# Routing, expert 0's sample products and the last expert's output tiles in another order

## The edit

In routing, TensorE's small products of tiles 5, 6 and 7 move to other places among the sixteen products of tile 8, and ScalarE's copies and exponentials of these tiles follow in the new order. In expert 0, the sample's w1/w3 products stand between the two w2 halves of the prompt, and their transposes inside the second half; VectorE's part moves in the same way. In the last expert, the closing work on the prompt's tiles starts one step earlier (j = 3) and takes more of each step; GpSimd copies the sample's scatter indices ahead of it; `centred` of the first sample tile goes before the second `chosen_half`.

```diff
--- before.py
+++ after.py
@@ -296,6 +296,7 @@
 
         Y_LOADS = ((0,), (1,), (2, 3), (4, 5), (6, 7), (8, 9))
         nth_last = lambda i: i if i < PT else i + 1
+        nth_var = lambda i: i if i <= PT else i + 1
 
 
         mod2_by_feature, mod2_rows_turned = sems("mod2_by_feature mod2_rows_turned")
@@ -814,10 +815,10 @@
                     pool.indirect_dma_start(out=dst, out_offset=None, in_=h2_rows,
                                             in_offset=bass.IndirectOffsetOnAxis(ap=idx[:, 0:1], axis=0)).then_inc(rows_gathered, 16)
 
-            def scatter(e, first=False, last=False):
+            def scatter(e, first=False):
                 for idx, kept, ready, added, src, dst in (
                         (add_idx_s, idx_q, out_s_ready, out_s_added, out_s, y_rows.rearrange("t (q n) -> (t q) n", n=QW)),
-                        (add_idx_p, idx_p, out_p_ready, out_p_added, out_p, y_rows))[:1 if last else 2]:
+                        (add_idx_p, idx_p, out_p_ready, out_p_added, out_p, y_rows)):
                     if not first:
                         pool.wait_ge(added, 16 * e)
                         carrier()
@@ -848,25 +849,27 @@
                 own.leave(NE - 3)
 
             def last_power(i):
-                pool.wait_ge(var3_ready, nth_last(i) + 1)
+                pool.wait_ge(var3_ready, nth_var(i) + 1)
                 rstd = last_cols(i)[:, 3:4]
                 pool.tensor_tensor(rstd, rstd, half[:, 0:1], ALU.pow).then_inc(rstd3_ready, 1)
 
             indexed(NE - 1, ((add_idx_p[:, :], idx_p),), out_p_added, 16 * (NE - 1))
             pool.indirect_dma_start(out=chosen_in, out_offset=None, in_=y_rows,
                                     in_offset=bass.IndirectOffsetOnAxis(ap=add_idx_p[:, 0:1], axis=0)).then_inc(chosen_rows_in, 16)
-            for i in range(4):
+            indexed(NE - 1, ((add_idx_s[:, :], idx_q),), out_s_added, 16 * (NE - 1))
+            for i in range(PT - 1):
                 last_power(i)
-            scatter(NE - 1, last=True)
-            for i in range(4, PT):
-                last_power(i)
-            power2(var3_ready, rstd3_ready, ln_cols(2, 1), PT + 1)
+            pool.wait_ge(out_s_ready, NE)
+            pool.indirect_dma_start(out=y_rows.rearrange("t (q n) -> (t q) n", n=QW), out_offset=bass.IndirectOffsetOnAxis(ap=add_idx_s[:, 0:1], axis=0),
+                                    in_=out_s, in_offset=None, compute_op=ALU.add).then_inc(out_s_added, 16)
+            last_power(PT - 1)
+            last_power(PT)
+            power2(var3_ready, rstd3_ready, ln_cols(2, 1), PT + 2)
             pool.wait_ge(out_stored, 16 * PT)
             pool.wait_ge(last_ready, PT + 1)
             pool.indirect_dma_start(out=out, out_offset=bass.IndirectOffsetOnAxis(ap=add_idx_p[:, 0:1], axis=0),
                                     in_=out_p, in_offset=None).then_inc(chosen_rows_stored, 16)
-            for i in range(PT, TILES):
-                last_power(i)
+            last_power(PT + 1)
 
         @block.scalar
         def _(act):
@@ -1059,15 +1062,23 @@
             act.activation(m_tile[0], merged[:, :, 0:P], ACT.Copy).then_inc(first_merged_tile_taken, 1)
             act.wait_ge(affT_filled, 1)
             route("x1", 0)
-            for t in range(PT):
+            for t in range(PT - 2):
                 route("h", t)
                 if t:
                     route("exp", t - 1)
-                if t + 1 < PT:
-                    route("x1", t + 1)
+                route("x1", t + 1)
                 route("part", t)
                 if t:
                     route("aff", t - 1)
+            route("h", PT - 2)
+            route("exp", PT - 3)
+            route("part", PT - 2)
+            route("x1", PT - 1)
+            route("aff", PT - 3)
+            route("exp", PT - 2)
+            route("h", PT - 1)
+            route("aff", PT - 2)
+            route("part", PT - 1)
             route("exp", PT - 1)
             route("aff", PT - 1)
             act.wait_ge(h2_ready, PT)
@@ -1130,15 +1141,17 @@
 
             for j in range(KD):
                 silu_of(NE - 1, j, CAP)
-                if j == 4:
+                if j == 3:
                     summed(0)
                     summed(1)
-                elif j > 4:
-                    squared(j - 5)
-                    summed(j - 3)
-            for i in range(5, PT):
-                squared(i - 2)
-                summed(i)
+                elif j > 3 and j % 2 == 0:
+                    squared(3 * j // 2 - 6)
+                    summed(3 * j // 2 - 4)
+                    squared(3 * j // 2 - 5)
+                elif j > 3:
+                    summed((3 * j - 9) // 2)
+                    squared((3 * j - 11) // 2)
+                    summed((3 * j - 7) // 2)
             squared(PT - 2)
             squared(PT - 1)
             for i in range(PT, TILES):
@@ -1791,13 +1804,15 @@
             dve.tensor_scalar(idx_q[:, :], top_ranks[:, 1, 64:64 + NE], 4.0, quarter[:, 0:1], ALU.mult, ALU.add).then_inc(sample_choice_ready, 1)
             dve.tensor_copy(idx_s[:, :], top_ranks[0:CAP_S, 1, 64:64 + NE]).then_inc(sample_choice_ready, 1)
             dve.wait_ge(last_rows_in, 80)
-            prompt_out(0, 1)
-
-            xs_copied(0)
-            dve.wait_ge(sample_silu_done, 1)
-            dve.tensor_tensor(silu_s, silu_s, abs_ps[:, 1, :], ALU.mult).then_inc(sample_g_ready, 1)
-            dve.wait_ge(sample_g_turned, 1)
-            dve.tensor_copy(gT[:, :, CAP_P:CAP].rearrange("p (q c) n -> p c q n", c=2), gs_ps).then_inc(sample_gT_ready, 1)
+
+            def sample_g():
+                xs_copied(0)
+                dve.wait_ge(sample_silu_done, 1)
+                dve.tensor_tensor(silu_s, silu_s, abs_ps[:, 1, :], ALU.mult).then_inc(sample_g_ready, 1)
+                dve.wait_ge(sample_g_turned, 1)
+                dve.tensor_copy(gT[:, :, CAP_P:CAP].rearrange("p (q c) n -> p c q n", c=2), gs_ps).then_inc(sample_gT_ready, 1)
+
+            prompt_out(0, 1, sample_g)
             dve.wait_ge(sample_choice_ready, 1)
             sample_out(0, 3)
             xs_copied(1)
@@ -1819,7 +1834,7 @@
                                          op0=ALU.add, op1=ALU.mult).then_inc(y_centred, 1)
 
             def finished(i):
-                dve.wait_ge(rstd3_ready, nth_last(i) + 1)
+                dve.wait_ge(rstd3_ready, nth_var(i) + 1)
                 dve.wait_ge(y_centred, i + 1)
                 y = y_in[i]
                 dve.scalar_tensor_tensor(out=y, in0=y, scalar=last_cols(i)[:, 3:4], in1=ln2b_b,
@@ -1839,30 +1854,42 @@
                 own.settle()
                 own.did(dve.bn_stats(bn2[:, 6 * h:6 * h + 6], out_p[:, cols]))
 
-            def step(i):
-                centred(i)
-                if i:
-                    finished(i - 1)
-                if i + 2 < PT:
-                    mean(i + 2)
-
             for j in range(KD):
                 gated_silu(NE - 1, j, CAP)
-                if j == 4:
+                if j == 3:
                     mean(0)
                     mean(1)
-                elif j > 4:
-                    step(j - 5)
-            step(3)
+                elif j == 4:
+                    centred(0)
+                    mean(2)
+                    centred(1)
+                elif j == 5:
+                    finished(0)
+                    mean(3)
+                    centred(2)
+                    finished(1)
+                    mean(4)
+                elif j == 6:
+                    centred(3)
+                    finished(2)
+                    mean(5)
+                    centred(4)
+                elif j == 7:
+                    finished(3)
+                    mean(6)
+                    centred(5)
+                    finished(4)
+                    mean(7)
+            centred(6)
             sample_out(NE - 1, 3 * NE - 2)
-            step(4)
-            step(5)
+            finished(5)
+            centred(7)
+            finished(6)
+            finished(7)
             chosen_half(0)
-            step(6)
-            step(7)
-            finished(PT - 1)
-            mean(PT)
-            mean(PT + 1)
+            for i in range(PT, TILES):
+                mean(i)
+            centred(PT)
             chosen_half(1)
             own.settle()
             own.did(dve.tensor_copy(carry[:, 0:1], half[:, 0:1]))
@@ -1871,10 +1898,9 @@
             own.settle()
             dve.tensor_scalar(cols[:, 7:8], cols[:, 1:2], LN_EPS, None, ALU.add).then_inc(var3_ready, 1)
             centre(out_p, out_p, cols, ln2g_b)
-            dve.wait_ge(rstd3_ready, PT + 1)
+            dve.wait_ge(rstd3_ready, PT + 2)
             spread(out_p, cols, ln2b_b, last_ready)
-            for i in range(PT, TILES):
-                centred(i)
+            centred(PT + 1)
             for i in range(PT, TILES):
                 finished(i)
 
@@ -2206,10 +2232,10 @@
 
             turn_h(0, PT - 2)
             rows_out(PROMPT_PAIRS, 0, at={
```

(50 more changed lines are left out.)

## What the kernel has to compute

```python
y = merged @ w_o
x = LN(ALPHA * x + g1 * y, ln1_g, ln1_b)
h = LN(x) * (1 + sc2) + sh2
aff = softmax(h @ r_w + r_b)                # 16 experts
gate, idx = top_k(aff.T, cap)               # per expert: its cap best tokens
xg = h[idx]
out = (silu(xg @ w1) * (xg @ w3)) @ w2 * gate
y = zeros.at[idx].add(out)                  # scatter-add over all experts
x = LN(ALPHA * x + g2 * y, ln2_g, ln2_b)
```

## The kernel as it stood

| | before |
|---|---|
| median of 3 runs | 2632.63 us (2632.36 to 2634.59) |
| the profiled execution | 2635.66 us, span 2633.8 us |
| mean granted TensorE clock | 0.982 |
| TensorE busy (PE) | 2522.8 us, 96% of the span |
| VectorE, ScalarE, GpSimd busy | 1030.0, 453.8 and 382.8 us |
| share of the chain that ended last | PE 89%, DVE 3%, POOL 2%, ACT 2%, DMA 2% |

### Its profile

The page is one execution under the profiler, slowest core; times in us unless marked ns, Lnnn a source line. Parts: engine busy times, 40 slices in busy tenths (PEclk is TensorE's granted clock), DMA queues, the critical chain, the costliest instruction groups (busy, mean ns, idle before and its releaser), DMA issues.

```text
span 2633.8 us, 33353 instructions
## 1 busy us (share of the span) xinstructions
PE 2522.8 (96%) x13536; PEld 1809.4 (69%) x13536; DVE 1030.0 (39%) x1885; ACT 453.8 (17%) x840; POOL 382.8 (15%) x481
## 2 busy tenths in 40 slices
PE   7999999999999999999999999579999999999995
PEld 3555666677777777777767744267788878888784
DVE  2566776422354534553454467750000000000005
ACT  1234776100111100011011111120000000000003
POOL 1334443000000000000130012011111111111113
PEclk8999999999999999999999999889999999999998
DMA  7003113101011011110111062519877787677774
GB/s 267 24 16 96 34 49 113 41 25 40 16 48 40 25 32 32 40 49 24 32 40 32 33 224 96 194 59 316 278 261 242 244 277 269 234 274 249 271 255 174
DMA packets 217200, 333.71 MB, mean 127 GB/s; under 512 B 7040, under 2 KB 97440, under 8 KB 217104
## 3 DMA queue, kind: packets, MB, share of 16 engines
q1 hardware_dynamic: 208912, 309.88, 34.4%
q0 software_dynamic: 8192, 22.49, 3.3%
HBM read 306.10 MB, written 26.25 MB: 126 GB/s over the span
## 4 chain that ended last, share of the span: by engine, by line
PE 89%; DVE 3%; POOL 2%; ACT 2%; DMA 2%; issue 1%; SPq 1%; DVEq 0%; POOLq 0%; ACTq 0%
PE PS L2057 39%; PE PS L2245 21%; PE PS L2259 8%; PE PS L1966 6%; PE PS L2150 5%; PE PS L2252 2%; PE PS L2008 2%; POOL RT L681 2%; ACT RT L909 2%; PE PS L1935 1%; DMA R<-in_w_in_dram 1%; PE PS L2018 1%; PE PS L2227 1%; PE PS L1893 1%; DMA R<-in_e_w_dram 1%
## 5 line engine op out<-in xcount | busy, mean ns | idle before, releaser
L2245 PE MATMUL PS<-RQ,R 128*128 128x160 f32 (+1 forms) x3072 | 426.5, 299 | 3.6 <-DMA R<-in_e_w_dram 3.6
L2245 PEld LDWEIGHTS PS<-RQ,R 128*128 128x128 f32 x3072 | 418.9, 191 | 4.3 <-DMA R<-in_e_w_dram 3.9
L2057 PE MATMUL PS<-R,RW 128*128 128x320 f32 x1040 | 286.7, 432 | 0.0
L2057 PE MATMUL PS<-RQ,RT 128*128 128x320 f32 x1040 | 285.2, 432 | 0.0
L2057 PEld LDWEIGHTS PS<-R,RW 128*128 128x128 f32 x1040 | 197.2, 190 | 81.7 <-issue 0.2
L2057 PEld LDWEIGHTS PS<-RQ,RT 128*128 128x128 f32 x1040 | 197.2, 190 | 81.7 <-issue 0.2
L1723 DVE TENSOR_TENSOR RQ<-RQ,PS 128x160 f32<-128x160 f32 (+1 forms) x128 | 40.8, 319 | 495.1 <-ACT RQ L1082 495.1
L2259 PE MATMUL PS<-R,RQ 128*128 128x512 f32 x512 | 224.0, 595 | 0.5 <-DVE RQ L1723 0.5
L665 POOL TENSOR_TENSOR carried<-half 128x1 f32<-128x1 f32 x156 | 55.3, 354 | 933.7 <-DVE RQ L1729 495.0
L1966 PE MATMUL PS<-R,RW 128*128 128x512 f32 (+1 forms) x480 | 177.3, 527 | 2.7 <-DMA R<-in_w_in_dram 2.7
L2259 PEld LDWEIGHTS PS<-R,RQ 128*128 128x128 f32 x512 | 96.0, 190 | 121.5 <-issue 121.5
(11 more groups left out here) (330 smaller groups left out, 2881.9 us busy)
## 6 DMA issues: line engine op xcount, KB each, us to landing
R<-in_e_w_dram SPq DMA_DIRECT2D x80, 2048.0 KB, 10.6
RV<-in_e_w_dram SPq DMA_DIRECT2D x16, 2048.0 KB, 7.8
RW<-in_w_in_dram SPq DMA_DIRECT2D x39, 512.0 KB, 4.0
R<-in_w_ada_dram SPq DMA_DIRECT2D x16, 1024.0 KB, 5.3
RT<-in_w_in_dram SPq DMA_DIRECT2D x13, 512.0 KB, 5.3
RT<-in_p_all_dram SPq DMA_DIRECT2D x24, 256.0 KB, 3.3
RY<-in_x_dram SPq DMA_DIRECT2D x10, 512.0 KB, 3.3
y_rows<-RW SPq DMA_DIRECT2D x10, 512.0 KB, 2.6
```

What stands on the lines that cost most here:

```text
L2057: last = pe.matmul(dst[:, h, :], a[:, k, :], b[:, k, HN * h:HN * h + HN], start=k == 0, stop=k == depth - 1)
L2245: last = pe.matmul(ab_ps[j % 2][:, m, 0:n], w_half[c][:, k, (j % 4) * P:(j % 4 + 1) * P], xgT[:, k, 0:n], start=k == 0, stop=k == KD - 1)
```

## Expected

The prediction took the kernel to be bound by TensorE, 96% of the span busy, except at three seams. Its terms summed as 9 + 6 + 4 = 19 us, so 2613.5 us, range 2608 to 2621.

## Timing with the edit

New time over old: 0.9918, so faster.

The changed kernel takes 2611.38 us (median of four runs, 2610.60 to 2612.78) beside 2632.90 us before (the three runs above and one more): 0.9918 of it, 95% interval 0.9901 to 0.9935, that is 21.5 us less. Its profiled execution took 2610.60 us, with a span of 2608.8 us; TensorE's busy time fell from 2522.8 to 2517.0 us and its mean granted clock rose from 0.982 to 0.986.

What follows compares the result with a forecast made beforehand.

Steps and rivals of the forecast that it cites:

- three seams: Routing, expert 0 to 1 and the tail, the exceptions to TensorE being the limit: 9, 6 and 4 us to gain.
- Routing: forecast 9 us: Before expert 0's sort: tile 8's output-projection products fill TensorE's 7.66 us wait, sort starts near 1669.5, about 9 us off.
- one step of it: Routing: VectorE's tile chain sets the pace, tile 7's rows ready at about 1662, the sort starting near 1669.5.
- From expert 0 to 1: forecast 6 us: Expert 1's weight loads start about 6.6 us sooner; 4.7 us plus half of 3.3 us, together about 6 us.
- not 4.7: Expert 0 to 1: with loads about 6.6 us sooner, TensorE's own work becomes the limit, which leaves 4.7 us.
- half of 3.3: Expert 1: 240 products take 35.91 us against 32.6 at later experts' pace; half the 3.3 us expected back.
- the caution about this term: Expert 1's slow products: only half of 3.3 us expected back, and only if the pause causes them.
- Tail: forecast 4 us: Copied indices and earlier tiles bring the sample scatter 3 us, the fetch 4 to 5 us forward; about 4 us remain.
- The strongest case against: Denser VectorE and ScalarE tile work stalls last expert, sample gather lands late, routing gains nothing: about 2638 us.

## Looking back

### Why the prediction was right, and where its terms were off

Forecast were 2613.5 us and 19 us less, from three seams where TensorE is not what limits the time; measured were 2611.4 us and 21.5 us less. The cause is as forecast: three waits that lay on the path to the end are gone, one ahead of the sort, one for expert 1's weights, one for the sample's rows in the tail. In the traces the stretches with these waits are 9.03, 8.45 and 7.01 us shorter. With each part of the change undone alone, the kernel took 2620.75, 2618.49 and 2617.72 us, that is 9.4, 7.1 and 6.3 us more than with the whole change, and these make 22.8 us. The runs with a part undone were made beside runs of the kernel before that were 1.8 us slower than in the first comparison, so these losses may be too large by that much; the stretches of their own traces give 9.4, 7.1 and 6.9 us. The three parts add up because the experts between the second seam and the tail take the same time in both kernels (752.93 and 752.94 us).

**Routing: forecast 9 us, the number right, one step of it not.** Before, TensorE waited 7.66 us for the affinities of one tile while products that did not need them stood behind in its program. With those products first, the sort started at 1669.44 instead of 1678.47 (forecast: near 1669.5), and putting the old order back cost 9.4 us. The forecast said that VectorE's chain on the tiles would then set the pace. It did not: TensorE was busy for all of the 30 us up to the sort, and the rows of the last prompt tile were ready 0.38 us before TensorE came to turn them. TensorE's own products set the pace. They and VectorE's chain ended so close together that the forecast time came out all the same, and that was luck.

**From expert 0 to 1: forecast 6 us, 8.45 in the two traces, 7.1 by undoing it.** The mechanism was right: the loads of expert 1's weights start when the sample's w1/w3 products end, and moving one w2 half behind these products gave the loads 7 us of products to hide under. What shows it is the run that kept the new order and held only the loads back to the end of that half: 2621.5 us, 10.2 more. Two terms were mis-sized. The products with the second half-matrix of expert 1's weights start 5.30 us sooner, not 4.7: counted from expert 0's first w2 product their start moved from 36.36 to 31.06 us, and TensorE's idle time up to it fell from 6.5 to 1.5 us. And the slow products behind the wait gave back 3.15 us (240 products in 35.91 us before, 32.76 after), where I had allowed half of 3.3. The rows say why they were slow: for 5.5 us behind a wait of 3.65 us the granted clock was 0.50, and with no wait for weights it stayed at 1.00. The lower of the engine's two levels, 1.2 GHz instead of 2.4, is what the Trainium skill's "TensorE: Matmul & The Clock Gate", section "What's actually happening", gives as the state of an idle array; the 0.50 behind the wait agrees. How long the low level lasts differs between executions: with the old order of the sample products put back, the same 240 products took 34.54 us behind a wait of 3.69 us, so the caution about this term was not groundless.

**Tail: forecast 4 us, 7.0 in the two traces, 6.3 by undoing it.** This is the term that was furthest off. The forecast moved the scatter of the sample's results forward by 3 us and the fetch of the sample's rows, which must follow it, by 4 to 5; measured were 3.9 and 7.6 (each counted from the end of the last w1/w3 product). What the forecast had not sized is that the fetch stood in SyncE's program behind the store of tile 5. Before, that store waited until 2608.56 (2607.28 + 1.28) for VectorE to finish the tile, and the fetch went out at 2608.97:

```profile
2607.28 1.28 DVE L1825 SCALAR_TENSOR_TENSOR RW<-RW,small,RY 128x1024 f32<-128x1024 f32 x1
2608.59 0.33 SPq L648 DMA_DIRECT2D out_dram<-RW  x1
```

That is 8.6 us behind the scatter's issue; after, the fetch went out 4.9 us behind it, as soon as the scatter had landed. The earlier tile work freed the queue, the earlier indices freed the scatter, and each gained by itself: with the early indices alone the tail took 42.4 us, with the early tiles alone 40.0, with neither 44.3, with both 37.4. That is 1.9 and 4.3 us of the 6.9, and together slightly more than their sum. Against this the last `chosen_half` no longer started as soon as the means of the two sample tiles were there: it waited 2.2 us (2591.79 to 2594.03) behind `centred` of the first sample tile. With the other order `centred` of that tile would come later; whether the end would come sooner wasn't tried.

**The strongest case against did not occur.** It was that denser work on VectorE and ScalarE would stall the last expert and that the sample's gathered rows would land late, with about 2638 us, a price for which no working was given. The last expert's 256 products took 34.79 us in both kernels; TensorE waited 1.39 us instead of 0.84 for the last gated result, a cost of 0.55 us. The transposes of the gathered rows of expert 0 began as its first w2 half ended (1761.67, the half by the chain until 1761.76).

What stays open: the two traces differ by 25.0 us, undoing the three parts one by one gives 22.8, and the medians differ by 21.5. The trace before is of an execution 2.8 us above the median, the one after of one 0.8 us below. One thing that differs between executions is how soon the clock rises again: the first 32 products of expert 0, which follow a long idle time and are the same in all these kernels, took 5.47 us at a mean granted clock of 0.69 in the changed kernel's trace, and between 5.19 us at 0.73 and 6.78 us at 0.54 in those of the experiments. How much of the gap this makes isn't shown.

### What to carry to other kernels

Look for an in-order engine that waits while its own program holds work that needs nothing from that wait; here the gain was the wait plus the slow clock behind it (a wait of 7.66 us gave 9.0), and it reached the end whole because no later stretch had slack. When a transfer starts at the end of some products, ask which other products could run after them instead of before. And read every queue as a program: a load behind a store waits for what the store waits for, so look at both delays: here shortening one gave 1.9 us, the other 4.3, and both 6.9.

### What the runs showed of the hardware

The same copy of 128 indices on GpSimd took 1.25 us in the kernel before, beside an operation of VectorE of 1.28 us with two tiles in SBUF as inputs. It took 0.18 us in the changed kernel, beside one of 0.32 us that reads one of its two inputs from PSUM (PS):

```profile
2597.55 1.28 DVE L1825 SCALAR_TENSOR_TENSOR RT<-RT,small,RY 128x1024 f32<-128x1024 f32 x1
2597.64 1.25 POOL L802 COPY add_idx_s<-idx_q 128x1 uint32<-128x1 uint32 x1
```

```profile
2550.02 0.32 DVE L1736 TENSOR_TENSOR RQ<-RQ,PS 128x160 f32<-128x160 f32 x1 [4.03 <-ACT RQ L1093]
2550.22 0.18 POOL L803 COPY add_idx_s<-idx_q 128x1 uint32<-128x1 uint32 x1
```

The Trainium skill's "GPSIMD Engine Reference", section "Specifications", says that GpSimd shares its interfaces to SBUF with VectorE and contends with VectorE instructions of two SBUF inputs; the rows agree. The scatter's own issue took 1.64 us before, with VectorE idle, and 2.41 us in the changed kernel, beside VectorE's work; in the runs with parts of the tail put back it took 1.63 and 1.64 us with VectorE idle and 2.47 us beside its work. So the early indices did not bring the fetch all they brought the scatter.
